# State-space inputs with chunks as rows, four quarters of a bank at a time, and two modulation steps moved

## The diff under test

The inputs of a block are computed with the operands exchanged: a group's 32 chunks become the rows of the output, and the states its columns. Four groups stand side by side in four quarters of the rows of bank 3. ScalarE copies the bank into a buffer (which is ZB, free at that point), and four transposes of 128x128 put the states back on the rows of bank 3, where VectorE reads them as before. Some of the modulation steps (written ada) move. The order on TensorE:

```diff
--- before.py
+++ after.py
@@ -627,14 +627,15 @@
     RPr, RPi = r(SL, G), r(SL, G)
     b1f, b2f = flat(raw[:, 0, :, :, :]), flat(raw[:, 1, :, :, :])
     b1, b2 = (b.rearrange("p (g h) -> p g h", g=G) for b in (b1f, b2f))
+    VC = flat(ZB)
     X, XZ = raw[:, 0, :, :, :], raw[:, 1, :, :, :]
     m2 = flat(raw)
     p1 = t2[:, 0:4 * G].rearrange("p (a g) -> p a g", g=G)
     Zs = H[:, :, T:N]
     sc1, sc2 = t["scratch_u"], t["scratch_y"]
     yf, uf = YF.rearrange("p m s c -> p m (s c)"), UF.rearrange("p m s c -> p m (s c)")
-    s = m.signals(pe="u_in_mm glu turned v_done k_done w_done z_done y_done",
-                  act="u_out z_silu cond dt er_exp trig rot_bank zc yp gelu gate",
+    s = m.signals(pe="u_in_mm glu turned v_done v_turned k_done w_done z_done y_done",
+                  act="u_out z_silu cond dt er_exp trig rot_bank vc zc yp gelu gate",
                   dve="dt_th trig_in ab ca rot back y_sum",
                   pool="zeroed tt0", pdma="par", dma="u_wrote_a u_wrote_b u_in_a u_in_b y_wrote y_in", adma="toe_a toe_b yl_wrote yl_in")
     u_wrote, u_in, toe = (s.u_wrote_a, s.u_wrote_b), (s.u_in_a, s.u_in_b), (s.toe_a, s.toe_b)
@@ -715,9 +716,19 @@
             pe.wait_ge(*s.rot_bank.at(fill(i, 3, 0) + 1))
             if i:
                 pe.wait_ge(*s.rot.at(i))
-            for g in range(BG):
-                mm = pe.matmul(bank[3][:, SC * g:SC * g + SC], ABT[:, g, :], UP[:, BG * i + g, :], start=True, stop=True)
+
+            for b in range(4):
+                for j in range(4):
+                    g = 4 * b + j
+                    mm = pe.matmul(bank[3][SC * j:SC * j + SC, P * b:P * b + P], UP[:, BG * i + g, :], ABT[:, g, :],
+                                   start=True, stop=True)
             mm.then_inc(*s.v_done.up())
+
+        def inputs_turned(i):
+            pe.wait_ge(*s.vc.at(i + 1))
+            for b in range(4):
+                mm = pe.transpose(bank[3][:, P * b:P * b + P], VC[:, P * b:P * b + P], m.ident)
+            mm.then_inc(*s.v_turned.up())
 
         def local(i):
             pe.wait_ge(*s.ca.at(i + 1))
@@ -765,15 +776,19 @@
         pe.wait_ge(*s.z_silu.at(KT))
         ada_tensor(m, ada, 4)
         inputs(0)
+        ada_tensor(m, ada, 2)
+        inputs_turned(0)
         local(0)
-        ada_tensor(m, ada, 4)
+        ada_tensor(m, ada, 2)
         for i in range(4):
             if i < 3:
                 turn_b(i + 1)
             turned_in(i)
             if i < 3:
-                ada_tensor(m, ada, 4)
+                ada_tensor(m, ada, 2)
                 inputs(i + 1)
+                ada_tensor(m, ada, 2)
+                inputs_turned(i + 1)
             turned_back(i)
             if i < 3:
                 local(i + 1)
@@ -808,6 +823,12 @@
                 if i and b == 0:
                     act.wait_ge(*s.v_done.at(i))
                 act.copy(flat(ABT[:, 4 * b:4 * b + 4, :]), bank[n % 3][:, :]).then_inc(*s.rot_bank.up())
+
+        def leave_inputs(i):
+            act.wait_ge(*s.v_done.at(i + 1))
+            if i >= 2:
+                act.wait_ge(*s.y_done.at(i - 1))
+            act.copy(VC, bank[3][:, :]).then_inc(*s.vc.up())
 
         def leave_local(i):
             KS = flat(ABs[i % 2]).rearrange("p (g n) -> p g n", g=BG)
@@ -843,11 +864,13 @@
             act.activation(Zs[:, i, :].rearrange("p (s c) -> p s c", s=SL),
                            tile_bank(KT + i).rearrange("p (c s) -> p s c", s=SL), ACT.Silu).then_inc(*s.z_silu.up())
         leave_turned(0)
+        leave_inputs(0)
         leave_local(0)
         ada_scalar(m, ada, 1)
         for i in range(4):
             if i < 3:
                 leave_turned(i + 1)
+                leave_inputs(i + 1)
             act.wait_ge(*s.z_done.at(i + 1))
             if i:
                 act.wait_ge(*s.y_done.at(i))
@@ -994,7 +1017,7 @@
 
         def turn_in(i):
             step()
-            dve.wait_ge(*s.v_done.at(i + 1))
+            dve.wait_ge(*s.v_turned.at(i + 1))
             if i:
                 dve.wait_ge(*s.w_done.at(i))
             v = bank[3][:, :].rearrange("p (g c) -> p g c", g=BG)[:, :, 0:SC - 1]
```

## The program it belongs to

```python
def s5_mixer(x, w_in, ...):
    u, z = jnp.split(x @ w_in, 2, axis=-1)
    ug = u.reshape(bsz, seqlen, SSM_GROUPS, SSM_GROUP)          # 64 groups of 16
    ...
    bu = jnp.einsum("blgh,gph->blgp", ug, b_bar)                # inputs to the states
    states = lax.associative_scan(_ssm_combine, (a_seq, bu), axis=1)[1]
    y = jnp.einsum("blgp,ghp->blgh", states, c_mat).real + d_skip * ug
    y = gelu(y); y = y * sigmoid(y @ w_glu + b_glu)
    return (y * silu(z)) @ w_out
...
mod_x = jnp.split(silu(c) @ ada_w[l] + ada_b[l], 9, axis=-1)    # the modulation rows
```

## Where the time went without the edit

| what | value |
|---|---|
| measured time, median of 3 runs | 3583.55 us (3575.3 to 3583.8) |
| time of the profiled execution | 3589.12 us |
| its span in the profile | 3587.8 us |
| TensorE busy, matmul / weight load | 3177.7 us (89%) / 2606.5 us (73%) |
| VectorE / ScalarE busy | 1692.0 us (47%) / 987.6 us (28%) |
| mean granted clock | 0.929 |
| modulation steps in the state-space layer | about 260 to 382 us of the span |
| `inputs` (L719), all four blocks | 128 matmuls, first at 264.8 us, last at 368.4 us |

### Profiler output for the unedited kernel

One profiled execution on the slowest core, in us unless ns is written; L12 is line 12 of the kernel. 1 busy time (PEld: TensorE's weight loads), 2 busy tenths in 40 slices (PEclk: granted clock), 3 DMA queues, 4 the chain that ended last, 5 costly groups with the idle time before them and its releaser, 6 DMA issues.

```text
span 3587.8 us, 41226 instructions
## 1 busy us (share of the span) xinstructions
PE 3177.7 (89%) x17574; PEld 2606.5 (73%) x17574; DVE 1692.0 (47%) x2667; ACT 987.6 (28%) x1492; POOL 67.3 (2%) x99
## 2 busy tenths in 40 slices
PE   7988797899977969999987889999899989876899
PEld 7976485777777948887724568888788868773798
DVE  5684153157755643333244443332433243675554
ACT  3311131122233332222213332222322223222443
POOL 0011100000000000000000000000000000000000
PEclk9997698989998989999969999999999999987999
DMA  5548642323423422323200012223232323100254
GB/s 199 186 145 281 212 146 76 140 95 127 150 93 132 153 72 94 102 81 122 77 24 1 1 47 89 99 78 109 73 105 76 101 103 124 35 27 0 83 174 132
DMA packets 70168, 373.56 MB, mean 104 GB/s; under 512 B 18504, under 2 KB 19816, under 8 KB 35104
## 3 DMA queue, kind: packets, MB, share of 16 engines
q1 hardware_dynamic: 53744, 350.77, 28.3%
q0 software_dynamic: 6160, 17.26, 1.6%
q10 hardware_dynamic: 10080, 2.89, 0.5%
HBM read 365.16 MB, written 3.29 MB: 103 GB/s over the span
## 4 chain that ended last, share of the span: by engine, by line
PE 81%; DVE 11%; ACT 3%; DMA 2%; issue 2%; ACTq 1%; POOL 0%; DVEq 0%; SPq 0%; POOLq 0%
PE bank L274 17%; PE bank L275 17%; PE bank L276 17%; PE bank L1162 3%; PE bank L2007 2%; PE bank L761 2%; PE bank L2499 1%; DMA ring<-in_ada_s 1%; PE bank L2492 1%; PE bank L581 1%; PE bank L2023 1%; PE bank L1947 1%; DVE w_lo L261 1%; PE bank L1250 1%; PE bank L1750 1%
## 5 line engine op out<-in xcount | busy, mean ns | idle before, releaser
L261 DVE TENSOR_TENSOR w_lo<-ring,w_hi 128x1024 fp32r<-128x1024 f32 (+3 forms) x527 | 572.0, 1093 | 711.9 <-ACT w_hi L253 710.5
L274 PE MATMUL bank<-x_hi,w_hi 128*128 128x256 f32 (+1 forms) x2480 | 842.7, 340 | 58.4 <-DVE x_lo L340 36.5
L275 PE MATMUL bank<-x_lo,w_hi 128*128 128x256 f32 (+1 forms) x2480 | 836.5, 337 | 0.0
L276 PE MATMUL bank<-x_hi,w_lo 128*128 128x256 f32 (+1 forms) x2480 | 836.2, 337 | 0.0
L253 ACT CAST w_hi<-ring 128x1024 fp32r<-128x1024 f32 (+3 forms) x527 | 491.3, 943 | 909.8 <-PE bank L276 811.5
L274 PEld LDWEIGHTS bank<-x_hi,w_hi 128*128 128x128 f32 x2480 | 473.1, 191 | 114.6 <-issue 24.2
L275 PEld LDWEIGHTS bank<-x_lo,w_hi 128*128 128x128 f32 x2480 | 473.2, 191 | 50.3 <-issue 1.2
L276 PEld LDWEIGHTS bank<-x_hi,w_lo 128*128 128x128 f32 x2480 | 473.2, 191 | 49.6
L274 PE MATMUL bank<-u_hi,w_hi 128*128 128x512 f32 (+1 forms) x704 | 263.9, 375 | 3.4 <-DVE w_lo L261 3.3
L276 PE MATMUL bank<-u_hi,w_lo 128*128 128x512 f32 (+1 forms) x704 | 255.4, 363 | 0.0
L275 PE MATMUL bank<-u_lo,w_hi 128*128 128x512 f32 (+1 forms) x704 | 255.3, 363 | 0.0
(11 more groups left out here) (523 smaller groups left out, 4259.1 us busy)
## 6 DMA issues: line engine op xcount, KB each, us to landing
ring<-in_ada_s SPq DMA_DIRECT2D x40, 1024.0 KB, 9.6
ring<-in_conv_in SPq DMA_DIRECT2D x32, 1024.0 KB, 4.9
ring<-in_ada_r SPq DMA_DIRECT2D x32, 1024.0 KB, 5.0
ring<-in_f00a SPq DMA_DIRECT2D x22, 1024.0 KB, 4.9
ring<-in_f01a SPq DMA_DIRECT2D x22, 1024.0 KB, 4.9
ring<-in_f10a SPq DMA_DIRECT2D x22, 1024.0 KB, 4.9
ring<-in_f11a SPq DMA_DIRECT2D x22, 1024.0 KB, 5.0
ring<-in_ple SPq DMA_DIRECT2D x32, 640.0 KB, 3.9
```

What stands on the lines that cost most here:

```text
L261: dve.tensor_tensor(fr(lo[:, 0:w]), self.ring[:, c % NS, at:at + w], hi[:, 0:w], SUB).then_inc(*self.lo_done.up())
L274: pe.matmul(out, wh, xh, start=start and k == 0, stop=False)
L275: pe.matmul(out, wh, xl, start=False, stop=False)
L276: mm = pe.matmul(out, wl, xh, start=False, stop=stop and end)
```

## Timing with the edit

Change in run time: +0.14%.

The changed kernel takes 3588.39 us (median of 20 runs, 3580.96 to 3592.32). The kernel before took 3582.73 us in the same comparison (20 runs, 3575.3 to 3586.82). The ratio is 1.0014, with a 95% interval of 1.0007 to 1.0020: about 5 us slower.

A forecast was written before the change was run, and what follows sets the result against it. The prediction took the kernel, where the change acts, as bound by turns by modulation-weight loads and TensorE. Its terms, 5 - 2 + 0 to -2, were read as about 2 to 3 us won: 3580 us, range 3567 to 3592.

The forecast's parts named there:

- The removed work: TensorE's product of the inputs in each block: 3.76 us at full clock, to become 1 to 2 us.
- The transposes: Four added on TensorE in each block, put at about 0.5 us.
- the gain in block 1: Block 1: 3 us from no longer waiting for two loads, plus 2 us from the shorter product.
- the shorter product at the lower clock: Block 1, where the old product took 7.04 us at the lower clock: 2 us more won.
- the product no longer waits for the last two of four loads: Block 1: `inputs` needs only the first two modulation steps ahead of it, giving 3 us.
- Block 0: Local products come 1 to 2 us later, behind two more modulation steps; 2 us lost in the sum.
- The sum: Whole kernel: 5 - 2 + 0 to -2, read as about 2 to 3 us won.
- the late slots: Blocks 2 and 3: two slots are freed a little later, which may cost up to 1 us each.
- The term for blocks 2 and 3: TensorE's saving there goes into the wait for the loads; late slots may cost up to 1 us each.
- The rival named for a slower time: Thinner TensorE work keeps its clock low longer; with late slots 3596 us. Slower by over 0.3%: chance 0.15.

The follow-up runs named there:

- the repeated kernel before: The kernel before, unchanged, run and traced a second time as a full kernel: 3583.59 us, ratio 0.9997 (0.9986 to 1.0007).
- the comparison of 11 runs: Four full kernels on one chip with 11 runs each, beside 33 runs of the kernel before (median 3584.82 us).

## Review

### Why the prediction was wrong

**The main cause.** The change joins two parts that undo each other: modulation steps moved to right behind the product of the inputs, and a product so short that it no longer fills the time in which their loads run (15.0 us of product in four blocks become 4.2 us, with 2.6 us of transposes). In kernels cut off behind the state-space layer, on one chip, the kernel before took 564.9 us and the new layout with every step in its old place 565.1 us (564.4 to 565.5); with the steps moved as well it took 568.7 us (566.0 to 573.3). Putting the old product back as pure extra work beside the new one brought that to 564.0 us (563.5 to 566.5). The moved steps with the old product and the old layout took 562.0 us (554.5 to 566.6), on another chip. So the moved steps cost where the product is short, and not where it is long. That much the timed runs show. What follows is read from traces, mostly one of each kernel, and explains it in part.

The moved steps put off the local products of block 0 (the products inside a chunk), and its outputs start 2 to 3 us later: 47.7 to 48.5 us behind the first turned weights of block 0 with the whole change, 49.1 us with the moved steps alone, against 45.6 and 45.9 us in two of the three traces of the kernel before. From there to the outputs of block 2 the moved steps alone need 67.3 us, the short kernel before 75.1 us: they win back far more than they lost. With the short product too it is 75.4 us, and nothing is won back.

The traces put this down to the wait for loads. With the moved steps alone, TensorE waits 7.1 us for modulation weights; with the short product as well, 18.4 us. That is 11.3 us more for 10.8 us (15.0 - 4.2) of product saved. With the steps in their old places the short product lengthens this wait too, from 14.1 to 21.9 us, and there it costs nothing in the end, since about as much work was saved. TensorE in front of the outputs of block 2 in the short kernels (the product there is that of block 3), the moved steps alone:

```profile
358.22 1.92 PE L581 MATMUL bank<-ring,mod 128*32 128x512 f32 x16
360.07 3.76 PE L719 MATMUL bank<-t,t 128*128 128x32 f32 x32
363.76 3.60 PE L581 MATMUL bank<-ring,mod 128*32 128x512 f32 x16
372.50 0.63 PE L581 MATMUL bank<-ring,mod 128*32 128x512 f32 x3
372.71 3.60 PE L581 MATMUL bank<-ring,mod 128*32 128x512 f32 x29
```

and with the whole change:

```profile
361.52 1.92 PE L581 MATMUL bank<-ring,mod 128*32 128x512 f32 x16
363.26 1.06 PE L723 MATMUL bank<-t,t 128*32 128x128 f32 x32
364.13 1.90 PE L581 MATMUL bank<-ring,mod 128*32 128x512 f32 x16
372.70 0.63 PE L581 MATMUL bank<-ring,mod 128*32 128x512 f32 x3
372.92 1.88 PE L581 MATMUL bank<-ring,mod 128*32 128x512 f32 x13
376.11 1.06 PE L581 MATMUL bank<-ring,mod 128*32 128x512 f32 x8 [1.31 <-DMA ring<-in_ada_s]
380.46 1.94 PE L581 MATMUL bank<-ring,mod 128*32 128x512 f32 x8 [3.28 <-DMA ring<-in_ada_s]
```

In the first the four steps in front of the outputs run through (the group of 29 has no bracket), and the outputs can start at 376 us, 18 us behind the first step of the block. In the second the third and fourth wait for their weights, and the outputs start at 382 us, 21 us behind it.

The granted clock is a second part of the outputs' time. In the first kernel above the outputs of block 2 took 9.7 us, in the second 13.9 us, wholly at half clock. The matmul rows of the outputs' second line in the short kernels (line, operation, shapes, count, busy us, mean ns) show it over all four blocks, for the kernel before:

```profile
L751 PE MATMUL bank<-t,t 128*128 128x32 f32 x128 | 37.5, 385 | 0.0
```

for the new layout alone:

```profile
L762 PE MATMUL bank<-t,t 128*128 128x32 f32 x128 | 35.4, 368 | 0.0
```

for the changed kernel:

```profile
L762 PE MATMUL bank<-t,t 128*128 128x32 f32 x128 | 35.9, 371 | 0.0
```

for it with the old product added:

```profile
L764 PE MATMUL bank<-t,t 128*128 128x32 f32 x128 | 34.1, 356 | 0.0
```

and for the moved steps alone:

```profile
L751 PE MATMUL bank<-t,t 128*128 128x32 f32 x128 | 33.2, 348 | 0.0
```

The same 128 instructions have means of 385, 368, 371, 356 and 348 ns. They don't follow the times: the kernel before has the slowest outputs and is 3.8 us faster than the changed one. Over the whole stretch from 258 to 445 us the granted clock is 0.74 to 0.76 in all five traces. Over the timed short runs the mean granted clock is 0.875 before and 0.874 with the change, which at this length is 0.7 us by estimate (0.0012 of 569 us) out of 3.8 us: by this the clock is not what makes the changed kernel slower than the one before. With the old product added it rises to 0.882, by estimate 4.5 us (0.008 of 569 us) of the 4.7 us won, so there the clock may be most of it. The trace of that kernel doesn't show where it wins. TensorE waits 7.9 us for loads in place of 18.4 us, so most of the added work vanished in waits; its outputs of block 2 start 124.1 us behind the first turned weights, no earlier than with the change alone (123.4 us); and its lead of 2.5 us over the trace of the changed kernel (562.2 against 564.7 us) stands already where the layer's weights are first turned (256.5 against 258.9 us), before which the programs are alike.

The Trainium skill, "TensorE: Matmul & The Clock Gate" (section "What's actually happening"), says that "the default state is throttled, and activity releases the throttle". The traces agree with it in part: the granted clock has two levels, 1.2 and 2.4 GHz. But the lower one doesn't need an idle TensorE in front of it. With the moved steps alone TensorE shows as busy in all 40.00 us from 320 to 360 us, and the granted clock there is 0.79: full from 338 to 346 us, and 0.54 in the ten behind it, over the outputs' matmuls of 32 columns.

**The removed work was sized rightly.** The prediction put the new product, 32 rows of output for each group and four groups side by side, at 1 to 2 us a block; it took 1.06 us in place of 3.76 us, a factor of 3.5. The Trainium skill, "TensorEngine Tiling (Array Packing)" (section "Theoretical Speedup"), gives up to 4 times for a small dimension of 32 or less, and this trace agrees, within that bound. The transposes were put at 0.5 us and took 0.66 us.

**The step that failed: the gain in block 1. 5 us were promised, none was left.** Two terms made it up. The first, 2 us for the shorter product at the lower clock, rested on one trace, in which the old product took 7.04 us; in a second trace of the same kernel it took 3.76 us. The second, 3 us because the product no longer waits for the last two of four loads, is a time at which one piece starts, and was put into the sum as if nothing behind it waited. The full kernel with only block 0's steps put back shows both halves: the local products of block 1 began 34.7 us behind the first turned weights, against 38.9 us in the repeated kernel before, so the earlier start came; but the outputs of block 1 began 83.0 us behind them, against 80.5 us. In between TensorE waited four times for modulation weights, 7.4 us in all, where the kernel before waited once, 2.2 us. The prediction had said of blocks 2 and 3 that a saving goes into that wait, and had block 1 as an exception, which it is not.

In the changed kernel even the earlier start is gone, by the delay that came out of block 0 (below). The first two steps of block 1 began at 291.28 us in the short changed kernel and at 286.57 us in the short kernel before; although the product no longer waits for the last two steps, the new one started at 293.02 us and the old one at 291.49 us.

**Block 0 was mis-sized: 1 to 2 us stood for it in the prediction (2 us in its sum), and about 4 us it was** at the start of block 1's steps. The two steps that now stand ahead of the local products wait for their own loads (0.8 and 1.4 us), so the local products came later: ScalarE's first copy of them began at 271.87 us against 269.11 us. ScalarE then issues eight stores of them (the Toeplitz tiles that the outputs read, the DMA_DIRECT2D below), and these took longer too. ScalarE in the short kernel before:

```profile
272.34 8.61 ACTq L824 DMA_DIRECT2D t<-t  x8
280.99 0.59 ACT L593 COPY row<-bank 128x512 f32<-128x512 f32 x1 [8.68 <-issue]
281.47 1.57 ACT L810 COPY t<-bank 128x512 f32<-128x512 f32 x3
```

and in the changed one:

```profile
275.09 10.56 ACTq L845 DMA_DIRECT2D t<-t  x8
285.69 0.58 ACT L593 COPY row<-bank 128x512 f32<-128x512 f32 x1 [10.63 <-issue]
286.17 1.57 ACT L825 COPY t<-bank 128x512 f32<-128x512 f32 x3
```

TensorE needs those copies (L810, L825) for a free bank, and waited 9.2 us for it in place of 5.5 us. This delay is real but is not the whole of the measured loss, nor does it cost by itself: the moved steps alone have it too (9.7 us), and the short kernel with them took 562.0 us. And the full kernel with block 0 put back still took 3587.26 us (ratio 1.0011, 1.0002 to 1.0020); its steps waited 21.1 us for loads in all.

**The sum.** It was 5 us for block 1, less 2 for block 0, and 0 to -2 for the late slots, from which the prediction read 2 to 3 us; the terms give 1 to 3 us. With the gain of block 1 at nothing and block 0 at its size, what is left is a loss, as measured.

**The term for blocks 2 and 3 had the right mechanism.** The prediction said that the saving there goes into the wait for loads. It did, and in block 1 too. What it did not see is that the same work was worth keeping, once the moved steps made use of it.

**The rival named for a slower time had the direction, and its cause is not shown.** It was that thinner work keeps the clock low for longer, to 3596 us. The time moved that way, by under half as much (3588.4 us). But in the comparison of 11 runs it ran at a mean granted clock of 0.9296 and the kernel before at 0.9292 over 33, while it took 3588.1 against 3584.8 us; and the layout alone, whose work is as thin, took 3584.5 us at 0.9287. In the 20 runs of the first comparison the changed kernel had 0.9284, and the clocks of the kernel before are not on record there. A difference of 0.001 is 3.6 us here by estimate, as large as the loss, so the full kernels neither show this cause nor shut it out.

**What stays open.** The short kernels have 4 to 6 runs each, and the moved steps alone ran on another chip; a gain by them was not tried in the full kernel and is not shown clear of noise. Two traces of one kernel differ by 4 us over the layer (185.1 and 188.8 us before, 185.0 and 189.2 us changed, from the first turned weights to the matmuls behind the layer's outputs), as much as what is to be explained. How much of the loss of 3.8 us is the delay of block 0 and how much the waits behind it was not parted. In the full kernels the layout alone took 3584.5 us (ratio 1.0003, 0.9994 to 1.0012) and the changed kernel, repeated, 1.0007 (0.9997 to 1.0016), so there the two are not clearly parted.

### What to carry to other kernels

Where an engine waits for loads, shortening its work lengthens the wait: the short product alone brought the wait from 14.1 to 21.9 us and the time from 564.9 to 565.1 us. Two edits that are harmless one by one are not so together: the moved steps took 562.0 us with the long product and 568.7 us with the short one. So each part should be run by itself before they are joined. An earlier start of one piece is a gain only if nothing behind it waits: follow it to the next wait for a load. A term that rests on one stretch at the lower clock needs a second trace of the same kernel before it enters a sum.

### What was not expected of the hardware

Two traces of the same program differed by 7.9 us in span (3587.8 and 3579.9 us), and 7.6 us of it arose before 1100 us; from there to the end they parted by another 0.3 us. Timed runs of that program spread over 3572.5 to 3591.0 us. A change of 0.1% in this kernel can't be read from one trace of each side.

Adding 15.0 us of matmuls, without any reader of their result, made a kernel of 568.7 us faster by 4.7 us, with the mean granted clock up from 0.874 to 0.882.
